# A decoder layer on eight cores: the input tokens laid out with features across partitions, and their mean squares taken by a product across partitions

## The chip, the cores and the metric

One Trainium2 chip, all 8 cores in one launch. Two cores share one of four sequences: core 2b computes the first 1024 tokens of sequence b, core 2b+1 the last 1024. No core talks to another; the second of a pair computes the recurrence's inputs for the tokens ahead of its own again. The metric is device time in microseconds (us) of the slowest core.

## The reference, cut to what matters

```
def rms_norm(x, w):
    var = mean(x * x, axis=-1)
    return x * rsqrt(var + EPS) * w

h  = concat([meta, x], axis=1)              # 16 meta tokens ahead of 2048
hn = rms_norm(h, pre_norm_w)                # D_MODEL = 2048
z  = hn @ w_in + b_in                       # 2048 x 5120
x_lru, g_lru, u_conf, g_conf = split(z)     # 1024, 1024, 2048, 1024
xc     = causal_depthwise_conv(x_lru, width 4)
y_lru  = rg_lru(xc, ...) * silu(g_lru)      # linear recurrence over the tokens
v      = u_conf[:, :1024] * sigmoid(u_conf[:, 1024:])      # GLU
v      = silu(layer_norm(causal_depthwise_conv(v, width 31)))
y_conf = (v @ pw_w + pw_b) * silu(g_conf)
h      = h + rms_norm(concat([y_lru, y_conf]) @ w_out, post_norm_w)
```

The change touches only `hn`: how x reaches the chip, and how it is normalised and turned so that features lie across partitions, as the projection by `w_in` needs it.

## The kernel before

**Data.** Each core has 1024 own tokens (`xo`) and 1040 prefix tokens (`xp`: meta tokens and the first half of the sequence, or zeros and the meta tokens). HNT holds the normalised own tokens, [128 features, 16 feature blocks, 8 phases, 132]: a token's index modulo 8 is its phase, and the first 4 columns of each phase are a halo, the last 32 prefix tokens, which the width-31 convolution needs. HNTP holds the normalised prefix tokens, [128, 16, 1040]. All are bfloat16; x and the weights come in as float32.

**Front stage.** x comes in 17 tiles with tokens across partitions (`load_x`, XS, four buffers, on SyncE's DMA queue): 6 own tiles, the 32 halo tokens (tile 6), 2 own tiles, 8 prefix tiles. For each, ScalarE squares the 2048 features and sums them (`squares`), VectorE scales the sum and adds EPS (`prep`), ScalarE takes the root (`root`), VectorE the reciprocal, then multiplies x by it and by NPRE, the norm's weight spread over all partitions by four products at the start (`scale`, into HNB). TensorE turns the tile in 16 pieces of 128x128 (`transposes`, L337, into PSUM banks 6 and 7), and ScalarE and VectorE copy one bank each (`copy_t`, L695 and L954) into HNT or HNTP.

**GLU products.** For each of 8 channel groups j there are two weight blocks, `ub` (sigmoid half) and `ua`. Groups 0 to 2 are multiplied tile by tile as tiles come (`glu_part`, `ub`, `ua`, and for the halo's 32 columns `halo`); groups 3 to 7 in three pieces of 352 columns (`ub3`, `ua3`) over HNT with its halo. All products run through one function (`proj`, L352). Between pieces of groups 3 to 6 stand the transposes of the prefix tiles. ScalarE takes the sigmoid (`sigmoid_b`, `sigmoid3`, `sigmoid_h`), VectorE multiplies (`glu`, `glu3`, `glu_h`) into V, and SyncE ships V to DRAM (`ship_v`), from which it returns with phases across partitions (`fetch_v`).

**Later stages.** A loop over 8 channel groups begins with `xp(0, 0)`, the first product over HNTP: projections, both convolutions, gates and recurrence, interleaved by hand. Then follow layer norm, pointwise product, output projection and the post-norm. The change leaves these as they are.

**Order.** Every engine's instructions, and the two DMA queues' (SyncE's for x, V and the output; GpSimd's for weights and convolution taps), stand in the order in which the code writes them, and each waits on counting semaphores: v_hb counts normalised tiles, a_tr and v_tr copied ones, t_ub and t_ua finished GLU products, a_ub and v_v their evacuations. An engine that waits holds up all that stands behind. Weight blocks are loaded ahead by `load_win(q)` into 10 buffers, where q counts them in order of use.

Of the kernel before, what the change touches and what calls it, by code (L numbers as in the profile page):

```python
# [6 lines left out]
F32 = mybir.dt.float32  # L7
# [38 lines left out]
def u_n(j, h):  # L46

    return {(0, 0): 1, (1, 0): 2, (2, 0): 3, (0, 1): 4, (1, 1): 5, (2, 1): 6}[(j, h)] if j < 3 else 3 * j + h - 2


def u_before(j, h):

    if j < 2:
        return (0, 0) if (j, h) == (1, 1) else None
    if j == 3:
        return (2, h)
    return (1, h) if j == 2 else (j - 1, h)


def u_bank(j, h):  # L60
    if j < 2:
        return {(0, 0): 0, (1, 0): 2, (0, 1): 4, (1, 1): 0}[(j, h)]
    if j == 2:
        return 0 if h == 1 else 2
    return (2, 0, 4)[h]
# [22 lines left out]
def chain_free(S, kind, own, j, t):  # L88

    m = CHAIN.index((kind, own, j, t)) - 3  # L90
    if m < 0:
        return {-3: (S.v_v, u_n(7, 0)), -2: (S.a_ub, u_n(7, 2)), -1: (S.v_tr, 17)}[m]
    k2, o2, j2, t2 = CHAIN[m]
    return {"cv": S.v_xc, "r": S.a_r, "i": S.a_i}[k2], chain_n(o2, j2, t2)


def slot_free(S, n):

    if n < 0:
# [44 lines left out]
def build_program():  # L144
# [39 lines left out]
    with stack:  # L184
# [142 lines left out]
        def _(e):  # L327
            def transposes(i):
                e.wait_ge(S.v_hb, i + 1)
                if i == 0:  # L330
                    e.wait_ge(S.v_set, 2)
                else:
                    e.wait_ge(S.a_tr, i)
                    e.wait_ge(S.v_tr, i)
                n = rows(i)
                for k in range(KT):
                    ins = e.transpose(out=PST[TB + k // 8][:, k % 8, 0:n],  # L337
                                      in_=HNB[i % 3][0:n, k * 128:(k + 1) * 128], identity=ident[0:n, 0:n])
                ins.then_inc(S.t_tr, 1)
# [1199 lines left out]
```

## Time and profile before

| what | value |
|---|---|
| runs | 604.28 us median of 3 (604.03 to 604.31) |
| profiled execution | 605.7 us, span of its slowest core (core 1) 604.2 us |
| spans of the 8 cores | 599.4 to 604.2 us |
| TensorE busy | 574.4 us (95%) |
| VectorE, ScalarE, GpSimd busy | 339.9, 295.3, 85.7 us |
| HBM read, written | 115.82 MB, 10.55 MB |

The span is from the first to the last instruction of a core; the execution's own time is 1.5 us more. Busy times don't tell what the engine waited for: that is in the order of time. The granted clock is a share of 2.4 GHz; about a half is the lower level, 1.2 GHz.

### The profile page before, as it was taken

What the parts mean: (1) busy time and instruction counts of PE and PEld (TensorE: products, weight loads), DVE (VectorE), ACT (ScalarE), POOL (GpSimd) and SP (SyncE); (2) the same over time, 40 slices, a digit from 0 to 9 for tenths busy, and PEclk for the clock granted to TensorE, in tenths of its full rate; (3) what the DMA queues carried; (4) which work ended last, traced back from release to release, by engine and by line L of the source; (5) the groups of instructions that cost most, each with busy time, mean ns of one, the idle gap of its engine ahead of it and who ended that gap; (6) DMA issues with size and microseconds to landing.
All of it is one profiled execution on the core that took longest, in us unless ns stands there. A gap on an engine that the chain in (4) does not pass through costs nothing.

```text
span 604.2 us, 11008 instructions; the slowest of 8 cores (599.4 to 604.2 us)
## 1 busy us (share of the span) xinstructions
PE 574.4 (95%) x3872; PEld 328.3 (54%) x3872; DVE 339.9 (56%) x501; ACT 295.3 (49%) x451; POOL 85.7 (14%) x129
## 2 busy tenths in 40 slices
PE   4579999899999999999999999999999999999994
PEld 1568766566665555555555556544555444444442
DVE  4266455451134496878787877848726705344443
ACT  2349474652114657575767576626994004222211
POOL 1002000000101140413223131432210000000000
PEclk9999999899999999999999999999999999999998
DMA  8999999974899454545444444299999404444551
GB/s 183 231 234 237 220 237 226 235 134 88 136 180 155 87 92 86 93 81 93 80 80 79 80 78 79 37 143 170 171 170 182 177 1 140 139 140 142 171 173 73
DMA packets 30407, 83.57 MB, mean 138 GB/s; under 512 B 11249, under 2 KB 11377, under 8 KB 26993
## 3 DMA queue, kind: packets, MB, share of 16 engines
q0 software_dynamic: 11952, 43.52, 44.1%
q1 hardware_dynamic: 18402, 39.34, 22.4%
q8 instruction: 33, 0.54, 0.4%
q14 instruction: 20, 0.16, 0.1%
HBM read 115.82 MB, written 10.55 MB: 209 GB/s over the span
## 4 chain that ended last, share of the span: by engine, by line
PE 85%; DMA 7%; issue 3%; DVE 2%; ACT 1%; DVEq 0%; SPq 0%; ACTq 0%; POOLq 0%
PE ps L352 49%; PE ps L652 18%; PE ps L506 5%; PE ps L643 5%; DMA xs<-xp 3%; PE ps L533 3%; DMA win<-w_in_r 2%; PE ps L337 2%; DVE hnb L945 2%; DMA xs<-xo 1%; PE ps L520 1%; PE ps L516 1%; PE ps L602 1%; PE ps L590 1%; ACT jk L682 0%
## 5 line engine op out<-in xcount | busy, mean ns | idle before, releaser
L352 PE MATMUL ps<-hnt,win 128*128 128x512 bf16 (+3 forms) x1584 | 265.0, 323 | 7.4 <-ACT hnt L695 4.5
L352 PEld LDWEIGHTS ps<-hnt,win 128*128 128x128 bf16 x1584 | 136.8, 98 | 113.4 <-issue 8.3
L901 ACT ACTIVATE jk<-ps 128x512 bf16<-128x512 f32 x32 | 19.1, 596 | 107.7 <-PE ps L652 107.4
L352 PE MATMUL ps<-hntp,win 128*128 128x346 bf16 (+2 forms) x480 | 63.1, 283 | 0.4 <-issue 0.2
L652 PE MATMUL ps<-wout,yl 128*128 128x512 bf16 x256 | 60.0, 379 | 0.0
L652 PE MATMUL ps<-wout,yc 128*128 128x512 bf16 x256 | 60.0, 379 | 0.0
L352 PEld LDWEIGHTS ps<-hntp,win 128*128 128x128 bf16 x480 | 40.1, 97 | 20.7 <-issue 0.5
L1278 DVE TENSOR_TENSOR outt<-ps,npost 128x512 f32<-128x512 f32 x32 | 22.0, 690 | 45.3 <-ACT jk L901 44.9
L1310 POOL DMA_DIRECT2D win<-w_in_r x36 | 19.2, 534 | 190.9 <-PE ps L352 113.9
L682 ACT ACTIVATE jk<-xs 128x2048 bf16<-128x2048 f32 (+1 forms) x17 | 32.4, 1907 | 24.7 <-DMA xs<-xo 14.1
L652 PEld LDWEIGHTS ps<-wout,yl 128*128 128x128 bf16 x256 | 25.0, 98 | 30.2
L652 PEld LDWEIGHTS ps<-wout,yc 128*128 128x128 bf16 x256 | 25.0, 98 | 30.2
L945 DVE SCALAR_TENSOR_TENSOR hnb<-xs,vecs,npre 128x2048 bf16<-128x2048 f32 (+1 forms) x17 | 40.0, 2351 | 1.8
L1318 POOL CAST xcbp<-xmp 128x346 bf16<-128x346 f32 (+1 forms) x24 | 30.9, 1289 | 23.7 <-DVE xmp L1094 23.6
L506 PE MATMUL ps<-xl,dg__59 128*128 128x512 bf16 (+2 forms) x160 | 31.9, 338 | 0.0
L352 PE MATMUL ps<-hnt,wine 128*128 128x352 bf16 x192 | 30.3, 318 | 0.0
L337 PE MATMUL ps<-ident,hnb 128*128 128x128 bf16 (+1 forms) x272 | 19.9, 232 | 10.4 <-DVE hnb L945 7.4
L830 ACT ACTIVATE csq<-c 128x512 f32<-128x512 f32 x16 | 10.1, 630 | 39.3 <-DVE c L1160 39.3
L795 ACT ACTIVATE rp<-ps,vecs 128x346 f32<-128x346 f32 (+1 forms) x24 | 13.2, 549 | 30.1 <-DVE vecs L1123 16.2
L643 PE MATMUL ps<-st,pw 128*128 128x512 bf16 x128 | 27.8, 379 | 0.0
L877 ACT ACTIVATE sprime<-c,vecs 128x128 bf16<-128x128 f32 x64 | 25.5, 494 | 2.2 <-DVE c L1224 2.2
L337 PEld LDWEIGHTS ps<-ident,hnb 128*128 128x128 bf16 (+1 forms) x272 | 17.7, 106 | 14.3 <-issue 13.6
(132 smaller groups left out, 693.3 us busy)
## 6 DMA issues: line engine op xcount, KB each, us to landing
win<-w_in_r POOLq DMA_DIRECT2D x36, 512.0 KB, 8.2
dg<-taps POOLq DMA_DIRECT2D x16, 640.0 KB, 8.6
xs<-xo SPq DMA_DIRECT2D x8, 1024.0 KB, 12.2
xs<-xp SPq DMA_DIRECT2D x8, 1024.0 KB, 16.7
wout<-w_out POOLq DMA_DIRECT2D x16, 512.0 KB, 17.2
xe<-xo SPq DMA_DIRECT2D x8, 1024.0 KB, 6.4
out<-outt SPq DMA_DIRECT2D x32, 256.0 KB, 2.9
vd<-v SPq DMA_DIRECT2D x8, 264.0 KB, 10.3
```

Source lines behind the costliest of these rows:

```text
L337: ins = e.transpose(out=PST[TB + k // 8][:, k % 8, 0:n], in_=HNB[i % 3][0:n, k * 128:(k + 1) * 128], identity=ident[0:n, 0:n])
L352: ins = e.matmul(out, lhsT=WIN[win_slot(q)][:, k, :], rhs=rhs(k), start=(k == 0), stop=(k == KT - 1))
L506: ins = e.matmul(b[:, 0:n], lhsT=dg4[:, j * 4 + k, :], rhs=XL[j % 2][:, o + k:o + k + n], start=(k == 0), stop=(k == 3))
L643: ins = e.matmul(PSB[PW_BANK[m % 8]], lhsT=PW[ci][:, co * 128:(co + 1) * 128], rhs=ST[:, ci, 4 * hh:4 * hh + 4, :].rearrange("p a b -> p ( ...
L652: return e.matmul(PSB[(i % 2) * 4 + dsl], lhsT=y[:, cc % 8, i * 128:(i + 1) * 128], rhs=WOUT[cc][:, dsl * 512:(dsl + 1) * 512], start=(cc ...
L682: e.activation(out=JK[0:n, :], in_=XS[i % 4][0:n, :], func=AF.Square, accum_out=SQ[i]).then_inc(S.a_sq, 1)
L877: e.activation(out=SP_[:, g, :], in_=C[:, g, :], func=AF.Silu, bias=vcol("lnbP", g), scale=vcol("lnwP", g)).then_inc(S.a_s, 1)
L901: e.activation(out=JK2, in_=PSB[(i % 2) * 4 + dsl], func=AF.Square, accum_out=OSQ[i][:, dsl:dsl + 1]).then_inc(S.a_osq, 1)
L945: e.scalar_tensor_tensor(out=HNB[i % 3][0:n, :], in0=XS[i % 4][0:n, :], scalar=RS[i], in1=NPRE[0:n, :], op0=ALU.mult, op1=ALU.mult).then_i ...
L1278: e.tensor_tensor(out=OUTT[i % 2][:, sl], in0=PSB[(i % 2) * 4 + dsl], in1=NPOST[:, sl], op=ALU.mult).then_inc(S.v_on, 1)
L1310: e.dma_start(out=WIN[win_slot(q)], in_=win_d[WIN_COL[q]]).then_inc(d_win[win_slot(q)], 16)
L1318: e.tensor_copy(out=(XCBO if own else XCBP)[:, t0:t0 + n], in_=(XO if own else XP)[:, t0:t0 + n]).then_inc(S.p_xcb, 1)
```

## The change

x arrives with features across partitions, laid out so on the host: `xo_t` is 8 tiles, one per phase, of [128 features, 16 blocks, 132 columns] with the phase's 4 halo columns in front, and `xp_t` is 4 tiles of [128, 16, 260] prefix tokens. So the tile has the shape of its place in HNT or HNTP, and the transposes, the PSUM copies, the halo's tile and the halo products go, as do NPRE and its products: the norm's weight is now a scalar per partition. The sum of squares of a token now runs across partitions as well as blocks. ScalarE squares a half tile of 8 blocks into SQ, in float32 (`squares`); VectorE adds the 8 blocks of each column (`reduce`, into SSQ); TensorE multiplies the two halves' sums by a 128x128 matrix of 1/2048 in float32 (`square_sums`), which adds over partitions and leaves the mean square in every partition; ScalarE takes Ln, then Exp with scale -0.5 (`rsqrt`, into RS); VectorE multiplies x by the weight and by RS, one instruction for each of the 16 blocks (`scale`, in 4 chunks).

```diff
+        XS = [place("xs%d" % i, (KT, 132), F32, yl0 + i * 8448) for i in range(4)]
+        XSP = [place("xsp%d" % i, (KT, 260), F32, yl0 + i * 16896) for i in range(2)]
...
-            def transposes(i):
...
+            def square_sums(i):
+                e.wait_ge(S.v_red, 2 * i + 2)
...
+                for s in range(2):
+                    ins = e.matmul(PSB[6 + i % 2][:, 0:n], lhsT=MEAN, rhs=SSQ[i % 2][:, s, 0:n], start=(s == 0),
+                                   stop=(s == 1))
+                ins.then_inc(S.t_ssq, 1)
...
+            def squares(i, s):
...
+                e.activation(out=sq_half(i, s), in_=x_tile(i)[:, 8 * s:8 * s + 8, :], func=AF.Square).then_inc(S.a_sq, 1)
+
+            def rsqrt(i):
...
+                e.activation(out=RS[i % 2][:, 0:n], in_=PSB[6 + i % 2][:, 0:n], func=AF.Ln,
+                             bias=vcol("eps")).then_inc(S.a_lnx, 1)
+                e.wait_ge(S.a_lnx, i + 1)
+                e.activation(out=RS[i % 2][:, 0:n], in_=RS[i % 2][:, 0:n], func=AF.Exp, scale=-0.5).then_inc(S.a_rs, 1)
...
+            def reduce(i, s):
+                n = tokens(i)
+                e.wait_ge(S.a_sq, 2 * i + s + 1)
...
+                e.tensor_reduce(out=SSQ[i % 2][:, s, 0:n], in_=sq_half(i, s).rearrange("p k n -> p n k"), axis=AX.X,
+                                op=ALU.add).then_inc(S.v_red, 1)
...
+            def scale(i, c):
+
+                n = tokens(i)
+                e.wait_ge(S.a_rs, i + 1)
+                for k in range(4 * c, 4 * c + 4):
+                    ins = e.scalar_tensor_tensor(out=normed(i, k), in0=x_tile(i)[:, k, :], scalar=vcol("npre", k),
+                                                 in1=RS[i % 2][:, 0:n], op0=ALU.mult, op1=ALU.mult)
+                ins.then_inc(S.v_hn, 1)
...
+            def tile(i):
+                reduce(i, 0)
+                reduce(i, 1)
+                for c in range(4):
+                    scale(i, c)
...
+            for j in range(3, 7):
                 glu3(j, 0)
                 glu3(j, 1)
+                scale(5 + j, 0)
+                scale(5 + j, 1)
                 glu3(j, 2)
+                scale(5 + j, 2)
+                scale(5 + j, 3)
+                if j < 6:
+                    reduce(6 + j, 0)
+                    reduce(6 + j, 1)
```

GLU groups 0 to 2 are now multiplied in three pieces of 3, 3 and 2 tiles, halo included (`glu_tiles`). On SyncE's queue the x tiles are ordered by v_hn, which counts quarters of normalised tiles: tile 10 is asked for once tile 8 is normalised (v_hn 36), tile 11 once tile 9 is (v_hn 40). GpSimd's weight loads keep their order, with waits on the arrival of x tiles shifted to suit, and the first two loads of taps wait for the last tile's normalisation (v_hn 48).

**Place 1, an own tile on VectorE.** Before (two tiles; vecs holds sums of squares and their roots, hnb is the normalised tile, ps the turned one):

```order
L935 TENSOR_SCALAR vecs<-vecs 128x1
L954 COPY hnt<-ps 128x8x128
L941 RECIPROCAL vecs<-vecs 128x1
L945 SCALAR_TENSOR_TENSOR hnb_100<-xs_95,vecs,npre 128x2048
L935 TENSOR_SCALAR vecs<-vecs 128x1
L954 COPY hnt<-ps 128x8x128
L941 RECIPROCAL vecs<-vecs 128x1
L945 SCALAR_TENSOR_TENSOR hnb_101<-xs_96,vecs,npre 128x2048
```

Now (three tiles; sq are the squares, ssq their sums over 8 blocks):

```order
L864 TENSOR_REDUCE ssq_104<-sq_100 128x132 x2
L880 SCALAR_TENSOR_TENSOR hnt<-xs_94,vecs,rs_106 128x132 x16
L864 TENSOR_REDUCE ssq_103<-sq_99 128x132 x2
L880 SCALAR_TENSOR_TENSOR hnt<-xs_95,vecs,rs_105 128x132 x16
L864 TENSOR_REDUCE ssq_104<-sq_100 128x132 x2
L880 SCALAR_TENSOR_TENSOR hnt<-xs_96,vecs,rs_106 128x132 x16
```

The reductions of a tile stand right ahead of its own scalings, which depend on them by way of TensorE and ScalarE, and behind the scalings of the tile before.

**Place 2, groups 4 and 5 of the GLU.** On TensorE before, from group 4's first `ub3` on (wine_71 and wine_72 are its weights; L337 turns a prefix tile):

```order
L352 MATMUL ps<-hnt,wine_71 128x352 x16
L352 MATMUL ps<-hnt,wine_72 128x352 x16
L352 MATMUL ps<-hnt,wine_71 128x352 x16
L337 MATMUL ps<-ident,hnb_99 128x128 x16
L352 MATMUL ps<-hnt,wine_72 128x352 x16
L352 MATMUL ps<-hnt,wine_71 128x352 x16
L337 MATMUL ps<-ident,hnb_100 128x128 x16
L352 MATMUL ps<-hnt,wine_72 128x352 x16
```

Now (L326 is `square_sums` of tile 9, mu the matrix of 1/2048):

```order
L341 MATMUL ps<-hnt,wine_70 128x352 x16
L341 MATMUL ps<-hnt,wine_71 128x352 x16
L341 MATMUL ps<-hnt,wine_70 128x352 x16
L326 MATMUL ps<-ssq_104,mu 128x260 x2
L341 MATMUL ps<-hnt,wine_71 128x352 x16
L341 MATMUL ps<-hnt,wine_70 128x352 x16
L341 MATMUL ps<-hnt,wine_71 128x352 x16
```

And on VectorE now, from group 4's first `glu3` to the reductions for tile 10 (L904 is `glu3`, L909 the halo's mask, L880 the scaling of tile 9):

```order
L904 SCALAR_TENSOR_TENSOR v_78<-ps,vecs,sg_75 128x352 x2
L880 SCALAR_TENSOR_TENSOR hntp<-xsp_98,vecs,rs_106 128x260 x8
L904 SCALAR_TENSOR_TENSOR v_78<-ps,vecs,sg_75 128x352
L909 TENSOR_SCALAR v_78<-v_78,vecs 128x8x2
L880 SCALAR_TENSOR_TENSOR hntp<-xsp_98,vecs,rs_106 128x260 x8
L864 TENSOR_REDUCE ssq_103<-sqp_101 128x260
L864 TENSOR_REDUCE ssq_103<-sqp_102 128x260
```

Where two prefix tiles were turned within a group, one pair of small float32 products now stands. It waits for two reductions that stand behind the last `glu3` of the group before and behind half of the scaling.

## Rows read from the trace of the kernel before

**Rows 1.** The page: busy time, share and instructions of each engine

```profile
PE 574.4 (95%) x3872; PEld 328.3 (54%) x3872; DVE 339.9 (56%) x501; ACT 295.3 (49%) x451; POOL 85.7 (14%) x129
```

**Rows 2.** Windows: length, busy PE, PEld, DVE, ACT, POOL, clock, DMA share, GB/s

```profile
40.00:85.00 45.00, 43.09 (x605) 33.77 (x602) 25.92 (x36) 29.19 (x40) 4.24 (x9) 1.00 0.99 230
85.00:167.00 82.00, 79.87 (x604) 54.35 (x601) 30.96 (x50) 37.42 (x51) 6.35 (x12) 0.98 0.83 168
116.00:118.00 2.00, 1.66 (x16) 1.69 (x17) 0.75 (x3) 0.00 (x0) 0.00 (x0) 0.56 1.06 240
167.00:604.00 437.00, 429.26 (x2489) 224.00 (x2486) 265.53 (x383) 213.61 (x343) 71.16 (x97) 1.00 0.58 116
```

**Rows 3.** Timeline of PE: start, length, work, idle time before and its releaser

```profile
85.10 7.32 PE L352 MATMUL ps<-hnt,wine 128*128 128x352 bf16 x48
...
116.34 1.86 PE L337 MATMUL ps<-ident,hnb 128*128 128x128 bf16 x16 [2.13 <-DVE hntp L954]
118.00 3.37 PE L352 MATMUL ps<-hnt,wine 128*128 128x352 bf16 x16
...
166.84 7.22 PE L352 MATMUL ps<-hntp,win 128*128 128x348 bf16 x48
```

**Rows 4.** The chain that ended last: start, length, work (no overlap counted)

```profile
1.94 7.01 DMA xs<-xo
...
129.42 4.77 PE ps L352 x32
134.19 0.89 PE ps L337 x16
```

**Rows 5.** Timeline of PE at the layer norm's float32 products

```profile
407.54 1.89 PE L543 MATMUL ps<-sums,rstd 128*128 128x256 f32 x8
409.27 2.10 PE L352 MATMUL ps<-hnt,win 128*128 128x512 bf16 x9
```

**Rows 6.** Groups of DVE and ACT by form: busy us, mean ns, idle before

```profile
L945 DVE SCALAR_TENSOR_TENSOR hnb<-xs,vecs,npre 128x2048 bf16<-128x2048 f32 x16 | 37.6, 2351 | 1.7
L1136 DVE TENSOR_TENSOR yl<-io,yl 128x1024 bf16<-128x1024 f32 x8 | 16.0, 2000 | 0.2 <-DVE io L1129 0.2
L1148 DVE TENSOR_TENSOR sums<-sums,c 128x512 f32<-128x512 f32 x15 | 10.3, 688 | 1.2 <-DVE c L1160 1.2
L1109 DVE TENSOR_TENSOR io<-io,xmo 128x1024 f32<-128x1024 f32 x8 | 9.7, 1217 | 0.0
L972 DVE SCALAR_TENSOR_TENSOR v<-ps,vecs,sg 128x352 bf16<-128x352 f32 x15 | 8.7, 582 | 27.4 <-PE ps L352 26.6 <-ACT sg L711 0.6 <-issue 0.2
L977 DVE TENSOR_SCALAR v<-v,vecs 128x16 bf16<-128x16 bf16 x5 | 1.2, 235 | 0.5
L682 ACT ACTIVATE jk<-xs 128x2048 bf16<-128x2048 f32 x16 | 30.5, 1908 | 24.7 <-DMA xs<-xo 14.1 <-DMA xs<-xp 10.5
L870 ACT ACTIVATE msq<-msq,vecs 128x128 f32<-128x128 f32 x1 | 0.4, 402 | 0.0
L872 ACT ACTIVATE rstd<-msq 128x128 f32<-128x128 f32 x1 | 0.3, 311 | 0.1
L711 ACT ACT_TABLE_LOAD x3 | 3.8, 1283 | 0.1
```

**Rows 7.** Timeline of DVE: two small operations back to back

```profile
2.57 0.29 DVE L920 SCALAR_TENSOR_TENSOR onesblk<-iota_g,iota_h 128x128 bf16<-128x128 f32 x1
2.78 0.28 DVE L922 SCALAR_TENSOR_TENSOR rstd<-iota_g,iota_h 128x128 f32<-128x128 f32 x1
```

**Rows 8.** Timeline of DVE and PE around a tile handed over

```profile
36.22 2.35 DVE L945 SCALAR_TENSOR_TENSOR hnb<-xs,vecs,npre 128x2048 bf16<-128x2048 f32 x1
...
38.93 1.05 PE L337 MATMUL ps<-ident,hnb 128*128 128x128 bf16 x16 [0.86 <-DVE hnb L945]
```

**Rows 9.** Waits up to 134 us, and a DMA issue's size and landing time

```profile
POOL wine L1310 <- DMA xs<-xo: 19.2, 1, 19.2
...
xs<-xp SPq DMA_DIRECT2D x8, 1024.0 KB, 16.7
```

More of the change, by code:

```diff
@@ L43, with u_n, u_before, u_bank @@
     pass
[L46 to L65, printed above, removed]
+def u_n(j, p):
+    return 3 * p + j + 1 if j < 3 else 3 * j + p + 1
+def u_before(j, p):
+    if j < 3:
+        return (j, p - 1) if p > 0 else None
+    return (p, 2) if j == 3 else (j - 1, p)
+def u_bank(j, p):
+    return 2 * (j if j < 3 else p)
 def chain_n(own, j, t):
@@ L327, in _ @@
         def _(e):
-            def transposes(i):
-                e.wait_ge(S.v_hb, i + 1)
+            def square_sums(i):
+                e.wait_ge(S.v_red, 2 * i + 2)
                 if i == 0:
[L331 to L339, printed above, removed]
+                    e.wait_ge(S.v_mean, 1)
+                if i >= 2:
+                    e.wait_ge(S.a_lnx, i - 1)
+                n = tokens(i)
[3 more added lines that the diff above has]
+                ins.then_inc(S.t_ssq, 1)
             def half(bank):
@@ L721, in _ @@
-            e.wait_ge(S.v_one, 1)
-            e.activation(out=vcol("hin"), in_=vcol("one"), func=AF.Sqrt)
-            squares(0)
-            root(0)
-            for i in range(1, 6):
-                if i == 2:
-                    copy_t(1)
-                squares(i)
-                if i != 2:
-                    copy_t(i - 1)
-                root(i)
+            e.wait_ge(S.v_one, 1)
+            e.activation(out=vcol("hin"), in_=vcol("one"), func=AF.Ln)
+            for i in range(4):
+                squares(i, 0)
+                squares(i, 1)
+                rsqrt(i)
@@ L1006, in _ @@
+            for c in range(4):
+                scale(0, c)
+            tile(1)
+            tile(2)
+            tile(3)
+            reduce(4, 0)
+            reduce(4, 1)
             glu(0, 0)
             glu(1, 0)
-            prep(6)
-            copy_t(5)
-            scale(6)
-            prep(7)
-            prep(8)
-            scale(7)
-            copy_t(6)
-            scale(8)
-            copy_t(7)
-            glu(2, 0)
-            copy_t(8)
-            prep(9)
+            for c in range(4):
+                scale(4, c)
@@ L1020, in _ @@
+            reduce(5, 0)
+            reduce(5, 1)
+            glu(2, 0)
+            for c in range(4):
+                scale(5, c)
+            tile(6)
+            reduce(7, 0)
+            reduce(7, 1)
             glu(0, 1)
             glu(1, 1)
-            e.wait_ge(S.d_flag, 16)
-            glu_h(0)
-            glu_h(1)
-            scale(9)
-            prep(10)
-            scale(10)
-            prep(11)
-            prep(12)
-            glu(2, 1)
-            copy_t(9)
-            glu_h(2)
```

531 lines of the change are left out of this document (220 added, 311 removed).

## The prediction

> **What bounds the kernel now.** The page first: TensorE is busy 574.4 of 604.2 us, VectorE and ScalarE about half [rows 1]. Cut into stages, TensorE is at work 43.1 of 45 us from 40 to 85, 79.9 of 82 from 85 to 167 and nearly all of the rest, while VectorE is busy 25.9 and 31.0 us in the first two [rows 2]. The reader should see two things: any TensorE time saved between 40 and 167 us moves the end of the program, since all behind it is one long TensorE chain; and VectorE has some 19 and 51 us to spare there. Two marks serve as milestones: GLU group 3 begins at 85.10 us, the first product over HNTP at 166.84 [rows 3]. What the change does must show in these two, and what the second moves by, the end moves by, for the code behind it is the same.
>
> **What goes from TensorE's path.** A turned tile costs 0.89 us in the chain [rows 4]; 16 tiles and the small one make about 14.5 us, 11 of it past 40 us, when TensorE is full. The stall of 2.13 us ahead of 116 us goes as well, and with it what the clock took behind it: the next tile took 1.86 us and the next piece of 352 columns 3.37, where a tile takes 0.89 and a piece half of 4.77, about 1.7 us together [rows 3, 4]. GLU work stays the same: groups 0 to 2 were 4096 + 2048 + 192 columns per weight pass and are 6 x 8 x 132 = 6336 now. Added are 12 pairs of float32 products. The layer norm's four products of 256 columns took 407.54 to 409.27, 1.73 us, so 1.7 ns a column [rows 5]: 0.45 us for an own tile (2 x 132), 0.88 for a prefix tile (2 x 260), 7.1 us in all. If nothing else changed, the path would be 8 to 11 us shorter (11.2 or 14.5, with 3.8 for the stall, less 7.1).
>
> **What comes to VectorE.** Each operation by form [rows 6]. *Scaling*: one operation of 2048 elements took 2351 ns; now there are 16 small ones. Two float32 operations of 128 columns started 0.21 us apart, each 0.28 to 0.29 long [rows 7]; with 1.03 ns a further element (688 to 1217 ns for 512 to 1024) that is 0.215 us for 132 columns and 0.34 for 260: 3.4 us per own tile and 5.5 per prefix tile. Bounds: nothing gained by overlap, 0.29 and 0.42 us, so 4.6 and 6.7.
>
> *Reduction*: no such operation is in the trace. It reads 1056 (own) or 2080 (prefix) float32 values, each 528 or 1040 bytes behind the last, since the sum runs over blocks. Bound below: a contiguous float32 operation, 1217 ns for 1024, so 1.25 and 2.3 us each. The nearest row for the jumping read is y_lru, L1136, whose float32 input is read 32 bytes apart: 2000 ns for the same 1024 elements. It is 2.0 us in each of 8 instances, and its other operand and output are plain. That gives 2.06 and 4.06 us. I take this, because the read is the only thing that L1136 and L1109 differ in by much; the bound above is twice the contiguous time, 2.5 and 4.6, as if every value cost a second read. Per own tile VectorE then has 4.1 + 3.4 = 7.5 us where it had 2.35, a copy out of PSUM and two tiny ones.
>
> The Trainium skill's page "SBUF — State Buffer" says, in the note on SBUF "cachelines", that consecutive accesses run at full rate only within a line of 16 bytes, so that float32 can be read with a stride of up to 4 elements for free. By it both reductions pay, since every value is on a new line, and the row of L1136 (8 elements apart) agrees; read the other way, as a plain stream, the sum below would be some 20 us smaller.
>
> **Own tiles.** VectorE now does reductions, then must wait for its own tile's mean square before it can scale (place 1): nothing else stands between. The wait is a handover to TensorE of 0.35 us (VectorE ended at 38.57, TensorE began at 38.93 [rows 8]), 0.45 us of product, 0.40 and 0.31 us of Ln and Exp [rows 6] and three handovers of 0.1 us (as ahead of L872 [rows 6]): 1.8 us, 2.3 at the lower clock. So a tile takes 4.1 + 0.1 + 2.3 + 3.4 = 9.9 us, where before the whole own part ran at the pace of TensorE.
>
> The first half tile should be there at about 5.4 us (1 MB landed after 7.01 us from 1.94 [rows 4]; now the first half goes ahead), its squares 1.0 us later (half of 1908 ns [rows 6]), so reductions begin at 6.5. Eight tiles by 9.9 us, 79 us, make 85.7; the GLU evacuations among them are 6 of 0.55, 3.3 us, and ScalarE's table loads of 1.28 us, which the change sets ahead of Ln in tiles 4, 6 and 7, cost one more: 90 us. After the last scaling TensorE still has a quarter piece, four pieces of 132 columns (0.92 each) and one of 264 (1.84), with a handover 6.1 to 7 us. Group 3 begins at **97 us, 12 later** than 85.10.
>
> The loads hide behind this. Before, the last own tile had landed at about 56 us (the wait of 19.2 us for it ended there [rows 9]), with the same bytes and the same six weight blocks ahead. Tile 7 is wanted near 77 us now. Without that cover the cost would be the lateness itself; there are 20 us between.
>
> **Groups 3 to 7.** Before they took 81.7 us [rows 3]. Now group 3 is undisturbed: six pieces of 2.39 (4.77 for two [rows 4]) and one sum, 15.2 us. From tile 9's mean square on there is a ring, which one can read off place 2: sum product 0.88; three pieces of GLU 7.17; handover 0.1; `glu3` 0.58; mask and handover 0.33; half the scaling, 8 x 0.34 = 2.76; two reductions 8.12; handover to TensorE 0.35: 20.3 us for a turn, against 15.2 us of TensorE's own work in it. TensorE stands still about 5 us in every turn, more than the 2.13 us after which the granted clock was 0.56 for two microseconds [rows 2], near the lower of its levels (1.2 and 2.4 GHz); so the 1.7 us of above come on top: 22 us. There are three turns (tiles 9, 10, 11), then 14.3 us of undisturbed products. Together 15.2 + 66 + 14.3 = 95.5 us, **14 more** than before.
>
> Loads again: tile 10 is asked for when tile 8 is scaled, and its squares are wanted about one turn later. A prefix tile of 1 MB took 16.7 us (median) when the queues were full [rows 9]; the two halves are each as large, but the queues are emptier by then. With a turn of 22 us this is hidden; with one of 17 us a few us per turn would be open. The removed PSUM copies, HNT's evacuation and halo work gain nothing where VectorE waits for its own sum.
>
> **The sum.** 166.8 + 12 + 14 = 193 us for the first product over HNTP. 605.7 us of the profiled execution (span 604.2 and 1.5 around it) + 26 = 631.7; that execution is 1.4 us above the median of the runs, so **630 us**.
>
> **Rivals.**
> *A: the reductions run at contiguous speed, 1.25 and 2.3 us.* For it: it is a single-input operation, and the one row against it has two inputs. A tile takes 8.1 us, group 3 begins at 83 to 88 (the later figure if TensorE, which waits much of the time, is at the lower clock, 1.2 instead of 2.4 GHz). A turn takes 12.2 + 4.6 = 16.8 us, or 18.5 with the clock's fall. First HNTP product at 163 to 173: mostly **3 to 9 us slower, 610 us**.
>
> *B: faster.* Same reductions, but the clock holds, since the stall of 1.5 us per turn is shorter than 2.13 and one of 0.86 us did no harm [rows 8]; and TensorE, not VectorE, sets the pace of own tiles. Then the removed turning counts: from 3 us up to the 11 us of above, 593 to **601 us**. It decides at reductions near 1.6 us per 2080 elements plus short waits (12.2 + 3.2 = 15.4 us a turn), which is below the contiguous row; therefore only with luck in both places.
>
> *C: worse.* Small scalings don't overlap, 0.29 and 0.42 us each. An own tile then takes 11.1 us and a turn 21.0 + 1.7: 10 + 2 us more, **642 us**; with reductions at twice the contiguous time as well, 8 x 0.9 + 3 x 1.0 us on top, 652. Against it: the 0.21 us of [rows 7].
>
> *D: the change shifts nothing,* VectorE's idle time swallowing it. Against: the work is serial with TensorE in the ring, so idle time elsewhere doesn't help. Only as part of B.
>
> **How the numbers follow.** Forecast (slow reductions) 0.63, by itself 618 to 645; A 0.19, B with D 0.13, C 0.05. Range 604 to 646: it holds the forecast and A, and leaves out B's share and half of C's. This kernel can tell about 0.2% (1.2 us) from no change. Faster by more: 0.12, B's; within: 0.04; slower 0.84.
>
> **What would show each step.** Reductions of 2.0 to 2.1 us for 132 columns and about 4.1 for 260; scalings 0.21 us apart; group 3 at about 97 us; sum products (`square_sums`) of tiles 9 to 11 with 4 to 6 us of idle TensorE ahead, released by a VectorE reduction, and the clock near a half behind; first HNTP product near 193, and 437 us from there to the end as before. Wrong would be: reductions near 1.25 and 2.3 us (A), TensorE waiting for x or weights there instead of VectorE, or a stage behind 193 us that gives back or loses more than 1 us.

## The result, and the profile after

The changed kernel takes 643.86 us (median of 4 runs, 643.24 to 644.35) where the kernel before took 604.15 beside it: ratio 1.0657 [1.0639, 1.0676]. It is 39.7 us slower, 14 more than the forecast of 630. The profiled execution took 643.7 us, its span is 642.1. Some executions of these kernels, among them the first five of the changed kernel with deeper loads (659 to 671 us, experiment 8), ran at a lower granted clock on the cores of one die or both and took longer, and the ratios leave them out.

The page, first the engines, then the chain by line:

```profile
PE 575.8 (90%) x3608; PEld 328.0 (51%) x3608; DVE 402.5 (63%) x644; ACT 288.5 (45%) x434; POOL 85.7 (13%) x129
...
PE ps L341 47%; PE ps L614 17%; DVE ssq L864 6%; PE ps L470 4%; PE ps L605 4%; DVE hnt L880 3%; PE ps L497 3%; PE ps L326 2%; DVE hntp L880 1%; PE ps L484 1%; PE ps L480 1%; DMA xs<-xo_t 1%; PE ps L564 1%; PE ps L552 1%; ACT rs L655 0%
```

TensorE's busy time is nearly that of [rows 1], 575.8 against 574.4, although 264 instructions have gone; VectorE has 62.6 us more. The reductions (L864) and the scalings (L880) now stand in the chain that sets the end.

Windows of the same columns as [rows 2]:

```profile
40.00:85.00 45.00, 26.98 (x239) 19.79 (x240) 30.26 (x61) 15.24 (x21) 1.06 (x2) 0.78 0.52 141
...
135.00:138.00 3.00, 2.69 (x7) 1.79 (x8) 0.55 (x2) 0.48 (x1) 1.06 (x3) 0.50 0.92 373
205.00:642.00 437.00, 429.55 (x2490) 224.18 (x2488) 265.75 (x383) 213.89 (x344) 71.16 (x97) 1.00 0.61 118
```

From 40 to 85 us TensorE works 27.0 us where it worked 43.1, at a mean clock of 0.78. From the first product over HNTP on (205 us) nothing has changed: 429.6 us of work in 437, as in the last row of [rows 2]. So all of the loss lies ahead of it. The same milestones as [rows 3], on TensorE's timeline:

```profile
107.94 7.32 PE L341 MATMUL ps<-hnt,wine 128*128 128x352 bf16 x48
115.10 1.04 PE L326 MATMUL ps<-ssq,mu 128*128 128x260 f32 x4
...
135.31 2.07 PE L326 MATMUL ps<-ssq,mu 128*128 128x260 f32 x4 [4.85 <-DVE ssq L864]
137.18 8.70 PE L341 MATMUL ps<-hnt,wine 128*128 128x352 bf16 x48
...
157.89 2.07 PE L326 MATMUL ps<-ssq,mu 128*128 128x260 f32 x4 [4.86 <-DVE ssq L864]
...
181.12 2.07 PE L326 MATMUL ps<-ssq,mu 128*128 128x260 f32 x4 [4.85 <-DVE ssq L864]
...
205.13 1.05 PE L341 MATMUL ps<-hntp,win 128*128 128x348 bf16 x6
```

Group 3 begins at 107.94 (before 85.10, forecast 97), the first HNTP product comes at 205.13 (before 166.84, forecast 193). Between them lie 97.2 us (before 81.7, forecast 95.5). The new operations by form, with the columns of [rows 6]:

```profile
L880 DVE SCALAR_TENSOR_TENSOR hnt<-xs,vecs,rs 128x132 bf16<-128x132 f32 x128 | 34.8, 350 | 16.0 <-ACT rs L658 16.0
L864 DVE TENSOR_REDUCE ssq<-sq 128x132 f32<-128x1056 f32 x16 | 31.2, 1988 | 5.2 <-ACT sq L647 5.2
L864 DVE TENSOR_REDUCE ssq<-sqp 128x260 f32<-128x2080 f32 x8 | 30.2, 3808 | 0.0
L880 DVE SCALAR_TENSOR_TENSOR hntp<-xsp,vecs,rs 128x260 bf16<-128x260 f32 x64 | 26.2, 482 | 0.0
...
L647 ACT ACTIVATE sq<-xs 128x1056 f32<-128x1056 f32 x16 | 16.6, 1071 | 6.3 <-DMA xs<-xo_t 6.3
L647 ACT ACTIVATE sqp<-xsp 128x2080 f32<-128x2080 f32 x8 | 15.4, 1924 | 0.0
```

And VectorE's timeline of tiles 0 and 1, then the scalings of tiles 3 to 7, 16 in one row (L889 is the evacuation of a GLU product):

```profile
8.12 2.00 DVE L864 TENSOR_REDUCE ssq<-sq 128x132 f32<-128x1056 f32 x1 [4.97 <-ACT sq L647]
...
14.79 4.36 DVE L880 SCALAR_TENSOR_TENSOR hnt<-xs,vecs,rs 128x132 bf16<-128x132 f32 x16 [2.31 <-ACT rs L658]
19.07 3.86 DVE L864 TENSOR_REDUCE ssq<-sq 128x132 f32<-128x1056 f32 x2
25.27 4.36 DVE L880 SCALAR_TENSOR_TENSOR hnt<-xs,vecs,rs 128x132 bf16<-128x132 f32 x16 [2.34 <-ACT rs L658]
...
46.15 4.36 DVE L880 SCALAR_TENSOR_TENSOR hnt<-xs,vecs,rs 128x132 bf16<-128x132 f32 x16 [1.98 <-ACT rs L658]
...
58.46 4.36 DVE L880 SCALAR_TENSOR_TENSOR hnt<-xs,vecs,rs 128x132 bf16<-128x132 f32 x16 [3.03 <-ACT rs L658]
62.73 3.86 DVE L864 TENSOR_REDUCE ssq<-sq 128x132 f32<-128x1056 f32 x2
72.78 0.63 DVE L889 SCALAR_TENSOR_TENSOR v<-ps,vecs,sg 128x396 bf16<-128x396 f32 x1 [6.18 <-PE ps L341]
73.33 4.35 DVE L880 SCALAR_TENSOR_TENSOR hnt<-xs,vecs,rs 128x132 bf16<-128x132 f32 x16
...
85.23 4.36 DVE L880 SCALAR_TENSOR_TENSOR hnt<-xs,vecs,rs 128x132 bf16<-128x132 f32 x16 [3.78 <-ACT rs L658]
...
97.19 0.63 DVE L889 SCALAR_TENSOR_TENSOR v<-ps,vecs,sg 128x396 bf16<-128x396 f32 x1 [2.73 <-PE ps L341]
97.74 4.35 DVE L880 SCALAR_TENSOR_TENSOR hnt<-xs,vecs,rs 128x132 bf16<-128x132 f32 x16
```

The tiles run as place 1 of the order says: two reductions (3.86), a wait for the root (2.33), 16 scalings (4.36), a cycle of 10.5 us (14.79 to 25.27). From tile 4 on, the steps between first scalings are longer: 12.3, 14.9, 11.9 and 12.5 us.

### The profile page after: what moved, and what is told of

Read it like the earlier page. It is cut to its first block, busy times and chain, and to the rows that moved or that the text cites. A ratio compares the mean times of both kernels' runs of the same rounds, so it can differ in the third digit from the quotient of the medians.

```text
span 642.1 us, 10574 instructions; the slowest of 8 cores (638.6 to 642.1 us)
## 1 busy us (share of the span) xinstructions
PE 575.8 (90%) x3608; PEld 328.0 (51%) x3608; DVE 402.5 (63%) x644; ACT 288.5 (45%) x434; POOL 85.7 (13%) x129
## 4 chain that ended last, share of the span: by engine, by line
PE 82%; DVE 12%; issue 3%; ACT 1%; DMA 1%; DVEq 0%; ACTq 0%
PE ps L341 47%; PE ps L614 17%; DVE ssq L864 6%; PE ps L470 4%; PE ps L605 4%; DVE hnt L880 3%; PE ps L497 3%; PE ps L326 2%; DVE hntp L880 1%; PE ps L484 1%; PE ps L480 1%; DMA xs<-xo_t 1%; PE ps L564 1%; PE ps L552 1%; ACT rs L655 0%
## 5 line engine op out<-in xcount | busy, mean ns | idle before, releaser
L341 PE MATMUL ps<-hnt,win 128*128 128x512 bf16 (+4 forms) x1648 | 278.3, 327 | 9.4 <-DVE hnt L880 6.8
L341 PEld LDWEIGHTS ps<-hnt,win 128*128 128x128 bf16 x1648 | 148.2, 102 | 119.7 <-issue 15.4
L341 PE MATMUL ps<-hntp,win 128*128 128x346 bf16 (+1 forms) x384 | 60.0, 310 | 0.0
L326 PE MATMUL ps<-ssq,mu 128*128 128x132 f32 (+1 forms) x48 | 15.4, 466 | 49.4 <-DVE ssq L864 49.4
L341 PEld LDWEIGHTS ps<-hntp,win 128*128 128x128 bf16 x384 | 37.2, 98 | 20.2
L880 DVE SCALAR_TENSOR_TENSOR hnt<-xs,vecs,rs 128x132 bf16<-128x132 f32 x128 | 34.8, 349 | 15.1 <-ACT rs L658 15.1
L326 PEld LDWEIGHTS ps<-ssq,mu 128*128 128x128 f32 x48 | 10.5, 279 | 52.5 <-issue 51.8
L864 DVE TENSOR_REDUCE ssq<-sq 128x132 f32<-128x1056 f32 x16 | 31.2, 1992 | 5.4 <-ACT sq L647 5.4
L904 DVE SCALAR_TENSOR_TENSOR v<-ps,vecs,sg 128x352 bf16<-128x352 f32 x15 | 8.7, 583 | 36.1 <-PE ps L341 36.1
L864 DVE TENSOR_REDUCE ssq<-sqp 128x260 f32<-128x2080 f32 x8 | 30.3, 3816 | 0.0
L605 PE MATMUL ps<-st,pw 128*128 128x512 bf16 x128 | 27.8, 379 | 0.0
```

Of the source, the lines that this page charges most:

```text
L326: ins = e.matmul(PSB[6 + i % 2][:, 0:n], lhsT=MEAN, rhs=SSQ[i % 2][:, s, 0:n], start=(s == 0), stop=(s == 1))
L341: ins = e.matmul(out, lhsT=WIN[win_slot(q)][:, k, :], rhs=rhs(k), start=(k == 0), stop=(k == KT - 1))
L605: ins = e.matmul(PSB[PW_BANK[m % 8]], lhsT=PW[ci][:, co * 128:(co + 1) * 128], rhs=ST[:, ci, 4 * hh:4 * hh + 4, :].rearrange("p a b -> p ( ...
L864: e.tensor_reduce(out=SSQ[i % 2][:, s, 0:n], in_=sq_half(i, s).rearrange("p k n -> p n k"), axis=AX.X, op=ALU.add).then_inc(S.v_red, 1)
L880: ins = e.scalar_tensor_tensor(out=normed(i, k), in0=x_tile(i)[:, k, :], scalar=vcol("npre", k), in1=RS[i % 2][:, 0:n], op0=ALU.mult, op1= ...
```

## Experiments

Theory going in: the whole loss is VectorE's serial chain of reductions and scalings, with TensorE's clock on top. Rivals: late transfers of x; the layout itself (TensorE's or ScalarE's new work).

**1. The scaling's scalar an immediate number.** The forecast had taken the spacing of the small operations from [rows 7], whose scalars are immediates. This kernel leaves out the norm's weight.

```diff
-  e.scalar_tensor_tensor(out=normed(i, k), in0=x_tile(i)[:, k, :], scalar=vcol("npre", k),
+  e.scalar_tensor_tensor(out=normed(i, k), in0=x_tile(i)[:, k, :], scalar=1.0,
```

> The kernel after, with the scaling's per-partition weight replaced by the constant 1.0, so the norm's weight is left out of the output. The number and shape of the scalings stay. Theory 1 (a small operation on VectorE is longer when its scalar is read from memory): a scaling of 132 columns falls from 0.35 to about 0.29 us and the distance from one to the next from 0.27 to 0.21, 260 columns from 0.41 to 0.34; own tiles gain about 7 us in all, each of the three turns of the ring 0.6: near 635 us. Rival (the length comes from the sizes or the output's place, not from the scalar): nothing moves, 644 us.

Measured 637.13 us, 1.0549 [1.053, 1.0568]: 6.7 us less, 2 short of what was expected. The form and the first tile of it:

```profile
L880 DVE SCALAR_TENSOR_TENSOR hnt<-xs,rs 128x132 bf16<-128x132 f32 x128 | 27.1, 290 | 17.9 <-ACT rs L658 17.9
L880 DVE SCALAR_TENSOR_TENSOR hntp<-xsp,rs 128x260 bf16<-128x260 f32 x64 | 22.4, 423 | 0.0
...
14.46 3.39 DVE L880 SCALAR_TENSOR_TENSOR hnt<-xs,rs 128x132 bf16<-128x132 f32 x16 [2.30 <-ACT rs L658]
```

Each operation is 0.06 us shorter (290 against 350 ns, 423 against 482), and the 16 take 3.39 us, the 3.4 of the forecast. So the term was mis-sized because here a scalar read from memory costs 0.06 us per operation. Group 3 begins at 103.15, 4.8 earlier (expected: about 7); groups 3 to 7 gain 2.3.

**2. Squares laid out for the reduction.** ScalarE writes the 8 squares of a token side by side, the reduction reads them in a row.

```diff
-  SQ = [place("sq%d" % i, (KT, 132), F32, ...
+  SQ = [place("sq%d" % i, (2, 132, 8), F32, ...
-  e.activation(out=sq_half(i, s), in_=...
+  e.activation(out=sq_half(i, s).rearrange("p n k -> p k n"), in_=...
-  e.tensor_reduce(..., in_=sq_half(i, s).rearrange("p k n -> p n k"), ...
+  e.tensor_reduce(..., in_=sq_half(i, s), ...
```

> The kernel after, but ScalarE writes its squares with the 8 blocks of a column side by side, so that the reduction reads its float32 values in one line; the same sums. Theory 1 (the jumping read makes the reduction slow, and VectorE's chain sets the pace): a reduction falls from 1.99 to 1.25 us and from 3.81 to 2.3; own tiles gain 1.5 us each, a turn of the ring 3.0, and with stalls under 2 us perhaps the clock's 1.7 as well; 618 to 623 us. Rival (a reduction takes its time whatever it reads): 644 us, or more, if ScalarE's writes 32 bytes apart are slow (1.07 to 2 us a half tile; mostly hidden).

Measured 628.56 us, 1.0405 [1.039, 1.0421]: 15.3 us less, 6 to 11 short of what was expected. By form:

```profile
L864 DVE TENSOR_REDUCE ssq<-sq 128x132 f32<-128x1056 f32 x16 | 19.4, 1245 | 8.5 <-ACT sq L647 8.5
L864 DVE TENSOR_REDUCE ssq<-sqp 128x260 f32<-128x2080 f32 x8 | 18.2, 2310 | 3.1 <-ACT sqp L647 3.1
...
L647 ACT ACTIVATE sq<-xs 128x1056 f32<-128x1056 f32 x16 | 32.7, 2121 | 7.4 <-DMA xs<-xo_t 7.4
L647 ACT ACTIVATE sqp<-xsp 128x2080 f32<-128x2080 f32 x8 | 32.0, 4001 | 2.4 <-DMA xsp<-xp_t 2.4
```

The reductions fall to 1.25 and 2.31 us, the contiguous bound of the forecast: reading 528 or 1040 bytes apart costs 0.74 and 1.50 us each. But the jump has only moved: ScalarE's squares, now written 32 bytes apart, take twice as long (2.12 against 1.07 us), and VectorE waits for them for 8.5 and 3.1 us in all, where it had waited 5.2 and nothing; its wait for the root of tile 4 has grown from 3.03 to 6.54 us. Group 3 begins at 101.46, 6.5 us earlier instead of the 12 that eight tiles at 1.5 would give, while groups 3 to 7 gain 8.6, about as expected. The kernel has rival A's reductions but slower squares than A assumed, so its time, 18.6 us above A's 610, doesn't measure A itself. That consecutive float32 reads pay when each is on a new line of 16 bytes, as the Trainium skill has it ("SBUF — State Buffer", note on SBUF "cachelines"), agrees with the reductions' rows: a factor of 1.6 at both sizes.

**3. The next tile's reductions ahead of this tile's scalings.** Only the order changed, on VectorE and, to match, on ScalarE. The edit, shortened (the GLU evacuations keep their places between the tiles, but for `glu(2, 0)`, which now stands behind tile 5's scalings):

```diff
-  tile(i): reduce(i, 0); reduce(i, 1); scale(i, 0..3)
+  for i in range(7): reduce(i + 1, 0); reduce(i + 1, 1); scale(i, 0..3)
...
-  squares(i, 0); squares(i, 1); rsqrt(i)
+  squares(i + 1, 0); squares(i + 1, 1); rsqrt(i)
...
   glu3(j, 1)
-  scale(5 + j, 0); scale(5 + j, 1)
+  reduce(6 + j, 0)
+  scale(5 + j, 0)
   glu3(j, 2)
-  scale(5 + j, 2); scale(5 + j, 3)
-  reduce(6 + j, 0); reduce(6 + j, 1)
+  reduce(6 + j, 1)
+  scale(5 + j, 1); scale(5 + j, 2); scale(5 + j, 3)
```

> The kernel after with the order changed alone: on VectorE the reductions of the next tile stand ahead of a tile's scalings, on ScalarE the next squares ahead of Ln and Exp, and in groups 3 to 6 the reductions stand ahead of all or most of the scalings. Same operations. Theory 1 (the serial order, reduction, sum product, root, scaling, next reduction, sets the pace): an own tile takes 8.3 instead of 10.5 us, 16 us less in all, and a turn of the ring about 16 instead of 22.7, bounded then by VectorE's own 15.8 us, 20 us less: 606 to 612 us. Rival (the mere amount of VectorE's work, or the loads, set the pace): under 10 us gained, above 634.

Measured 631.96 us, 1.0452 [1.0435, 1.047]: 12 us less, a third of what was expected, and 2 more than the rival allowed. The own tiles gain 9.6 of 16 us (group 3 begins at 98.34); ScalarE waits 27.8 us there for own x, where it had waited 6.3. Groups 3 to 7 gain 2.0 of 20. Their first turn shows the idea working, the next two a new wait:

```profile
121.35 1.11 PE L326 MATMUL ps<-ssq,mu 128*128 128x260 f32 x4 [0.48 <-DVE ssq L864]
...
145.79 2.07 PE L326 MATMUL ps<-ssq,mu 128*128 128x260 f32 x4 [9.00 <-DVE ssq L864]
...
168.59 2.07 PE L326 MATMUL ps<-ssq,mu 128*128 128x260 f32 x4 [5.38 <-DVE ssq L864]
```

The engine named is VectorE, but it had itself waited. ScalarE's timeline ahead of the stall of 9.00 us:

```profile
133.46 1.94 ACT L647 ACTIVATE sqp<-xsp 128x2080 f32<-128x2080 f32 x1 [8.57 <-DMA xsp<-xp_t]
```

Tile 10 is asked for only when tile 8 is scaled, since they share a buffer. Once VectorE is no longer late, the transfer is. The forecast had said that with short turns a few us of loads would be open; this is that case.

**4. TensorE kept at work while it waits.** 22 products of 512 columns, whose result nobody reads, ahead of the sums of tiles 9 to 11.

```diff
   def square_sums(i):
+      if i >= 9:
+          e.wait_ge(S.a_lnx, i - 1)
+          for _ in range(22):
+              e.matmul(PSB[6 + i % 2], lhsT=ident, rhs=HNT[:, 0, 0:4, 0:128], start=True, stop=True)
       e.wait_ge(S.v_red, 2 * i + 2)
```

> The kernel after with 22 products of 512 columns (4.7 us, overwritten by what follows) ahead of the sum products of tiles 9, 10 and 11, where TensorE stood still for 4.85 us; nothing else changes. Theory 1 (the clock's fall behind the stall costs 1.7 us a turn, since the three GLU pieces are part of the ring): a turn takes 21 instead of 22.7 us, 639 us. Rival (the clock doesn't matter, VectorE alone sets the turn): 644 us.

Measured 637.88 us, 1.0555 [1.0539, 1.0571]: adding work makes it 6.0 us faster, 1 more than expected.

```profile
136.58 1.11 PE L330 MATMUL ps<-ssq,mu 128*128 128x260 f32 x4 [0.27 <-DVE ssq L868]
137.53 7.32 PE L345 MATMUL ps<-hnt,wine 128*128 128x352 bf16 x48
157.00 1.11 PE L330 MATMUL ps<-ssq,mu 128*128 128x260 f32 x4 [0.24 <-DVE ssq L868]
...
177.42 1.11 PE L330 MATMUL ps<-ssq,mu 128*128 128x260 f32 x4 [0.24 <-DVE ssq L868]
...
136.00:139.00 3.00, 2.73 (x16) 1.75 (x15) 0.81 (x2) 1.17 (x1) 1.05 (x3) 1.00 0.87 358
```

(The last row is a window.) The clock behind the wait is 1.00 where the changed kernel's was 0.50, the lower level; the sum takes 1.11 us instead of 2.07, the piece behind it 7.32 instead of 8.70, and a turn 20.4 us, where the forecast's ring without the clock had 20.3. The changed kernel's three turns take 20.2, 22.6 and 23.2 us: the first has its stall at its end, ahead of any fall, and in the other two the clock cost 2.2 and 2.8.

**5. The sums on TensorE.** No reduction on VectorE: squares in bfloat16, and TensorE adds the 16 blocks itself with a bfloat16 matrix of 1/2048. The order, the scalings and the layout of x stay.

```diff
-  for s in range(2):
-      ins = e.matmul(PSB[6 + i % 2][:, 0:n], lhsT=MEAN, rhs=SSQ[i % 2][:, s, 0:n], ...)
+  for s in range(2):
+      e.wait_ge(S.a_sq, 2 * i + s + 1)
+      for k in range(8):
+          ins = e.matmul(PSB[6 + i % 2][:, 0:n], lhsT=MEANB, rhs=sq_half(i, s)[:, k, :], ...)
```

> The kernel after without VectorE's reductions: ScalarE writes the squares in bfloat16 and TensorE adds all 16 blocks and the partitions in 16 products by a bfloat16 matrix of 1/2048 (0.93 us for an own tile, 1.75 for a prefix tile, where the float32 pair took 0.45 and 0.88 and the reductions 4.0 and 7.6 us of VectorE). Order as in after. Theory 1 (the reductions in VectorE's serial chain are the loss): an own tile takes about 7 us instead of 10.5 to 12, group 3 begins at 80 to 85 instead of 107.9, and the stalls of 4.85 us in the ring vanish, so that groups 3 to 7 take 79 instead of 97 us: 600 to 606 us, level with the kernel before. Rival (the many small scalings or the loads of x hold it as well): over 615 us.

Measured 607.66 us, 1.0058 [1.0043, 1.0073]: 36 of the 39.7 us are gone.

```profile
88.11 7.32 PE L342 MATMUL ps<-hnt,wine 128*128 128x352 bf16 x48
95.27 1.95 PE L327 MATMUL ps<-sqp,meanb 128*128 128x260 bf16 x16
97.06 14.48 PE L342 MATMUL ps<-hnt,wine 128*128 128x352 bf16 x96
...
168.24 7.22 PE L342 MATMUL ps<-hntp,win 128*128 128x348 bf16 x48
```

So the reductions, in their place in the chain, are what costs: without them and with all of the rest of the change the kernel is 3.5 us above the one before. ScalarE's squares take as long as before (1.08 us). TensorE pays 1.79 us for a prefix tile's sum (95.27 to 97.06). The time is 1.7 us above the expected range. Of what is left, 3.0 us stand in group 3's begin, and ScalarE's timeline of own tile 3 shows for what it waits:

```profile
33.06 1.08 ACT L648 ACTIVATE sq<-xs 128x1056 bf16<-128x1056 f32 x1 [4.83 <-DMA xs<-xo_t]
```

**6. Sums on TensorE, with the order of experiment 3** (its edit and that of experiment 5 together).

> The last kernel with the squares of the next tile ahead of Ln and Exp on ScalarE and with the changed places of the scalings, as in the run with early reductions. Theory 1: the mean square of a tile is now ready when VectorE ends the scaling before, so own tiles go at the pace of TensorE (6.2 us a tile) or of the loads (about 7): group 3 at 77 to 82 us, 597 to 602 us in all. Rival (loads, which in the run with early reductions made VectorE wait 16 us for squares of prefix tiles): within 1 us of the run before this one, or above it.

Measured 614.21 us, 1.0165 [1.0147, 1.0183]: a miss, 6.6 us slower than experiment 5 alone. Squares of the next tile stand ahead of this tile's root on ScalarE and wait for x there, so the root waits too: ScalarE waited 27.2 us in all for own x (19.7 in experiment 5), the first scaling comes at 15.49 instead of 12.04, group 3 at 91.08 instead of 88.11, and tile 11's sum stalls 3.28 us.

**7. The same with 2 of the 16 sum products.** Is TensorE's added work what is left?

```diff
-  for k in range(8):
+  for k in range(1):
```

> The last kernel with 2 of its 16 sum products per tile, so only 2 of 16 blocks enter the mean square and the output's norm is not the reference's. It shows what the 16 products cost TensorE, and what the layout would be worth if the sum were free. Theory 1 (TensorE is the bound again once the reductions are gone): 8 x 0.8 + 4 x 1.5 = 12 us less than the run before this one. Rival (loads or VectorE bound it): under 6 us less.

Measured 610.05 us, 1.0095 [1.008, 1.011]: 4 us less for some 13 us of products taken out, within the rival's 6. This kernel leaves 14 of the 16 blocks out of the mean square. Group 3 begins at 91.30, no earlier. The prefix sums gain 1.6 us each, and the sum of tile 11 then waits 4.71 us for squares instead of 3.28. In this order the own tiles are bound by the arrival of x (ScalarE waits 32.8 us in all for it), not by TensorE's sums.

**8. Deeper loads, on the kernel of experiment 5 and on the changed kernel.** The load of tile i waits for tile i-2 instead of the first half of tile i-1.

```diff
   if i >= 2:
-      e.wait_ge(d_x[(i - 1) % 4][0], 16 * ((i - 1) // 4 + 1))
+      e.wait_ge(d_x[(i - 2) % 4][1], 16 * ((i - 2) // 4 + 1))
```

> The kernel with the sums on TensorE, and in it one wait of SyncE changed: the load of own tile i is asked for when tile i-2 is in, no longer when the first half of tile i-1 is, as the kernel before had it, so that more bytes are on their way at a time. Theory (with the reductions gone the arrival of x bounds the own part: ScalarE waited 19.7 us in all for x there): the waits of the squares for x shrink, group 3 begins 2 to 4 us earlier than 88.11, and the time is 600 to 606 us, at or below the kernel before. Rival (the queues are full either way, and x and the weights only change places): the waits stay or move to the weights, 607 to 610 us.

> The changed kernel with the same one wait of SyncE changed and nothing else. Theory (VectorE's serial chain sets the own part, loads are hidden behind it): 643 to 645 us, as the changed kernel. Rival (late x is part of the 11 us by which group 3 was later than forecast): group 3 2 to 4 us before 107.94, 640 to 642 us.

> The changed kernel with the deeper loads once more, since the runs of it were disturbed on both dies. Theory (loads are hidden behind VectorE's chain): 643 to 645 us. Rival (late x is part of the 11 us by which group 3 was later than forecast): 640 to 642 us. The two undisturbed cores of the last profile (642.4 and 641.1 us, group 3 at 108.16 on one of them) speak for the theory.

With the sums on TensorE: 605.35 us, 1.0023 [1.0009, 1.0038], 2.3 us less. ScalarE's waits for own x shrink from 19.7 to 3.3 us and group 3 begins at 85.48, level with the 85.10 of [rows 3]. The rival is right in part: of the 16.4 us less of waiting group 3 gets 2.6, while TensorE's waits for weights ahead of it grow from 6.6 to 9.1 us. The changed kernel with the same edit was run twice; the first five runs are those named with the result and say nothing here, the second time it took 645.37 us, 1.066 [1.064, 1.068], group 3 at 107.51. So the loads were hidden in the changed kernel and bind once VectorE's chain is shorter, as here and in experiment 3. On the slowest core one load still binds, tile 11's second half:

```profile
145.46 1.48 PE L327 MATMUL ps<-sqp,meanb 128*128 128x260 bf16 x8 [3.43 <-ACT sqp L648]
...
169.50 5.75 PE L342 MATMUL ps<-hntp,win 128*128 128x348 bf16 x38
```

Two other cores of the eight have this stall, of 1.91 and 0.57 us, the other five don't. And the profiled execution, 608.39 us, lies 3 us above the median of this kernel.

**9. Tile 11's sum one product later**, and its squares, root and scalings behind the work of group 6.

```diff
   ub3(j, 1)
-  if j < 7:
+  if j < 6:
       square_sums(5 + j)
   ua3(j, 1)
   ub3(j, 2)
+  if j == 6:
+      square_sums(11)
```

> The kernel with the sums on TensorE and the deeper loads, and in it only the order around prefix tile 11 changed: its sum on TensorE stands behind the product ub(6,2) instead of behind ub(6,1), its squares, root and scalings one place later on ScalarE and VectorE. Tile 11's second half landed late and TensorE stood still 3.43 us ahead of the sum (141 to 145 us) and ran the sum at the lower clock. Nothing wants tile 11 scaled before the third product over HNTP. Theory: the stall goes, the first product over HNTP comes 3 to 4 us ahead of 169.50, 600.5 to 603 us, 0.2 to 0.5% faster than the kernel before. Rival (ScalarE, busy with tile 11 later, holds up the sigmoids of group 7 or the first products behind it): no gain, 604 to 607 us.

Measured 606.1 us against 605.1 in the same rounds, 1.0013 [0.9999, 1.0027]: no difference from before that can be measured. On TensorE's timeline of this kernel the stall is gone and the first HNTP product is at 166.27, on a core that began 3 us later than the one shown above (first sum at 9.12 against 6.18 us):

```profile
147.78 1.95 PE L327 MATMUL ps<-sqp,meanb 128*128 128x260 bf16 x16
...
166.27 7.22 PE L342 MATMUL ps<-hntp,win 128*128 128x348 bf16 x48
```

The gain of 0.2 to 0.5% over the kernel before that was expected didn't come, and the interval overlaps that of experiment 8. The eight cores point to why: the stall that the edit removes stood on three of them in experiment 8, and the 3.2 us between 169.50 and 166.27 compare an execution 3 us above its median with one at its median.

## Why the prediction was right, and where it missed

The side and the cause were right: VectorE's reductions, serial with TensorE and ScalarE, set the pace. The time lies in the range, 2 us below its upper end. The size was 14 us short, most of it in the own tiles: forecast 12 us later than before, they were 22.8 (group 3 at 107.94 against 85.10). Groups 3 to 7, forecast 14 us longer, were 15.5. By its steps:

- **Reductions of 2.06 and 4.06 us**: 1.99 and 3.81. The row of y_lru (32 bytes apart) was a good neighbour for 528 and 1040 bytes. With experiment 2's rows, 0.74 and 1.50 us of these are the jumping read.
- **Scalings of 3.4 and 5.5 us a tile: mis-sized.** 4.36 and, for two halves of 3.28, 6.6. The spacing taken from [rows 7] was of operations with immediate scalars; experiment 1 gives that spacing back. Seven own cycles lost 6.5 us to it, the last own tile 0.9. The size is nearly rival C's (4.6 and 6.7), the mechanism is not: the small operations do overlap (0.27 us apart, 0.35 long), but each is longer than assumed. That C's 642 lies next to the result is in part chance, as the next points show.
- **Start of the reductions at 6.5 us**: 8.12, since the squares of the first half tile began at 6.94, when it had landed, not at 5.4. With a wait of 0.22 us for the second half's squares, 1.8 us in the first scaling.
- **A cycle of 9.9 us**: 10.5. Scalings +0.93, reductions -0.26, wait 2.33 instead of 2.4.
- **4.6 us for GLU evacuations and a table load among the tiles: too little by 4.9.** Of the seven steps between first scalings (14.79 to 97.74, 82.95 us), seven cycles take 73.5, the rest is 9.45. The largest piece is tile 5: VectorE's glu(2,0) stands ahead of tile 5's scalings and waits 6.18 us for a product that on TensorE stands behind `square_sums(5)`. The step takes 14.87 us, 3.7 more than a cycle and one evacuation (10.5 + 0.63). The forecast counted only the evacuations' own time and did not ask what they wait for. The steps to tiles 4, 6 and 7 are 1.8, 1.4 and 2.0 us above 10.5, where it had counted 1.1, 1.3 and 1.7. Together these make group 3 begin at 107.9: 1.8 (start) + 6.5 (scalings) - 1.8 (reductions) - 0.5 (waits) + 4.9 (evacuations and table loads) + 0.9 (last scaling) = 11.8 us later at the last scaling's end, less 0.9 for a tail of 5.85 us instead of 6 to 7.
- **Groups 3 to 7, 95.5 us**: 97.2. The stalls (4.85 us, forecast "about 5", three times, each released by L864) and the clock (0.50 behind them) were as said. The three turns took 20.2, 22.6 and 23.2 us, 66.0 in all and 66 in the forecast, by two errors that cancel: the clock's toll of 1.7 us was set for each turn, while the first has none and the other two have 2.2 and 2.8 over the 20.4 of experiment 4. The 1.7 us were lost behind the last sum: 24.0 us from there, 22.4 with the clock held (experiment 4, 177.42 to 199.85). Inside a turn, half a tile's scalings are 0.5 us longer and the two reductions 0.6 shorter (7.5 for 8.12), so that the ring of 20.3 held.
- **The loads hidden**: right, by experiment 8's second kernel (645.37 us, no faster). That a shorter turn would open them was right as well (experiments 3 and 6).
- **437 us behind the first HNTP product**: right.
- **8 to 11 us to be had from TensorE if nothing else changed**: with the VectorE sums nothing of it shows. With the sums on TensorE, experiment 8's rows give 0.94 us for an own tile's sum (63.44 to 64.38) and 1.8 for a prefix tile's (92.64 to 94.44), 14.7 us for all; the turning that went was 14.5. This would account for the best version's coming only level with before; it isn't shown, since the one kernel with the sum products taken out (experiment 7) was bound by x:

```profile
63.44 1.10 PE L327 MATMUL ps<-sq,meanb 128*128 128x132 bf16 x16
64.38 6.56 PE L342 MATMUL ps<-hnt,win 128*128 128x264 bf16 x96
...
85.48 7.32 PE L342 MATMUL ps<-hnt,wine 128*128 128x352 bf16 x48
92.64 1.95 PE L327 MATMUL ps<-sqp,meanb 128*128 128x260 bf16 x16
94.44 14.48 PE L342 MATMUL ps<-hnt,wine 128*128 128x352 bf16 x96
```

Added up: 10.9 us in the own part, 1.7 in groups 3 to 7, and the rest of the 14, 1.3 us, is that the profiled execution of before lay 1.4 us above its median and that of after did not. The wait at tile 5 is gone in experiment 3, where glu(2,0) stands behind the scalings and the step takes 8.2 us, but other places changed there as well: no kernel moved glu(2,0) alone, so its 3.7 us are read from the trace and not shown by a run.

Two figures of rival A don't follow from the forecast's own terms: its tile adds up to 8.3 us, not 8.1 (9.9 less 1.6), and its milestones of 163 to 173 us would be 4 us faster to 6 slower, not 3 to 9 slower.

## What to carry to other kernels

When a change takes work off the bounding engine, write down the ring that the replacement closes (sum, root, scaling, sum) and price a turn of it; idle time elsewhere on those engines doesn't count. In such a ring, take each operation's price from a row with the same kind of operands, scalar from memory or immediate, contiguous or jumping, and for every evacuation in the queue ask what it waits for and not only how long it is. And when a stall is removed, look up which transfer was hidden in it: here ScalarE's slower squares (experiment 2) and late x (experiments 3 and 6) gave back part of what an edit had won.

## What the runs showed of the hardware

- VectorE's `scalar_tensor_tensor` with a per-partition scalar from memory took 0.06 us more than with an immediate (350 and 290 ns at 132 columns, 482 and 423 at 260).
- A reduction over 8 blocks that reads 1056 float32 values took VectorE 1.99 us with consecutive values 528 bytes apart and 1.25 us side by side; with 2080 values, 1040 bytes apart, 3.81 and 2.31.
- Squares written by ScalarE 32 bytes apart took 2.12 us for 1056 values, 1.07 written in a row; 4.00 and 1.92 for 2080.
- After 4.85 us without work TensorE's granted clock was 0.50, the lower level, from 135 to 138 us; with products whose result nobody reads in three such gaps it was 1.00 behind each, and the kernel was 6.0 us faster.
